# Tile addresses of the matmul operands, and a recast opening, in a two-block transformer kernel

## The chip, the cores and the metric

One core of a Trainium2 chip runs one program. The metric is the device time of one execution in microseconds (us). The kernel before: 2402.47 us, median of 3 runs (2400.74 to 2403.3). Engines are called PE (TensorE, products), DVE (VectorE), ACT (ScalarE), POOL (GpSimd) and SP (SyncE, which only issues transfers here).

## The reference

Two blocks on one sequence of T = 256 tokens, width 2048, all in float32:

```
xn = rmsnorm(x, norm_mix);  y = xn @ w_in                     # 2048 -> 7520 columns
mixed = concat(gated_delta_heads(y), rwkv7_heads(y))          # 8 and 16 heads, recurrent
h = x + mixed @ w_out
h = h + cross_attention(rmsnorm(h), rmsnorm(mem), wq, wk, wv, wo)
h = h + square(relu(rmsnorm(h) @ w_up)) @ w_down              # 2048 -> 8192 -> 2048
x = rmsnorm(h, norm_final)
y = x @ w_in_2;  two kinds of windowed attention, gated by silu;  y @ w_out_2
out = layer_norm(2**0.25 * x + y)
```

## The kernel before, in words

**Products.** Every float32 product is made of three products of a reduced float32 type ("fp32r"): a weight tile is split into a head (the value rounded, made by ACT at L677) and a rest (value less head, by DVE at L684), an operand likewise, and head x head, rest x head and head x rest are summed. The list `BLOCKS` holds the dense layers in order, as blocks of 512 weight columns (the first, "lora", has 384), each in 8 halves of 256 weight rows. SP loads a megabyte (two halves) at a time into one of four slots `weights_raw`, in the order of the blocks (`sync_stream`); heads go into a ring of four `weights_head`, rests over the raw slot into `weights_rest`. PE waits for a half's rest and then does 24 products (`tensor_block`). There are two kinds of block. In a *flipped* one (L717) a weight tile of 128 columns is stationary and 256 columns of the operand (1 KB of a partition's row) move past it: w_in, wk, wq, w_up, most of w_in_2. In a *plain* one (L720) 128 columns of the operand are stationary and 512 columns of weights (2 KB) move past: wv, w_out, wo, w_down, w_out_2, two blocks of w_in_2's eight in each part.

**Operands.** Four pairs of tiles (head and rest) hold the left-hand side: `operand` (first input projection, mem's k and v, w_out, wo, w_in_2, w_out_2), `second_operand` (wq and w_up), `mlp_hidden` (w_down); which block reads which is `operand_of`. All tiles are laid one behind another by `Room.take`, rounded up to 32 bytes; the first starts at byte 16,512 of each partition. Slots, rings and operand rows are multiples of 1 KB.

**Order.** PE, ACT, DVE and POOL each run a program whose order in the mixers and the second attention is written out in `ORDER`: a string of letters with repeats, each letter the next step of one chain (`b` a piece of the block stream, six products in a flipped block; `g` and `r` steps of the two recurrent mixers; `s` splits, `k` copies out of PSUM). So the stream of dense products is cut by short chains of small products that wait for ACT, DVE and POOL.

**Opening.** SP issues x (2 MB in one transfer), all constants, some 20 parameter rows, and then the weight stream. ACT squares the two token halves of x, POOL makes the scale, DVE two diagonal matrices of it. PE first waits for all parameter rows, transposes them (L2271), makes a bias table (L1080), and then turns x by products with the diagonals (`tensor_turn`, L819) in eight pairs of column tiles; ACT makes the heads (L828), DVE the rests (L839), all pairs, then both split the first four halves of weights, and lora begins once the last pair's rest is made.

Of the kernel before, what the change touches and what calls it, by code (L numbers as in the profile page):

```python
# [167 lines left out]
def pieces(b):  # L168
# [16 lines left out]
            "26bg17bg13b2r75br6br3br2br2br5brbrbr2br3br7brbr2brbr2brbrb2rbr2br2brbr3brbr3br5b2r24br2b2r25br10br4b"  # L185
            "r4br2bgr2g5brb2g3bgbrbrgbgr2bgrgbgrbgrbg2bgrbgrg2bgbrbrbg2rbg2brbg2bgr2gbgrbrbgbrbr2br2bg2rb3g6bg2bg"
            "rbgb2r8bgbg2bg8bgbgbg2bg4bgbgrbg2bg7bg2bg2bg2bgb2gbg2bg6br3bgbr4b3gr3br2g5bgr4bg4bg2bgrbrgbrgbrgbrgb"
            "rgbrgbrgbrgbrgb2rgbrgbrgbr2grbgrbgbr2brbg2b2r2b3g8b2g2brg2r9brg2bgbg2br2bgbr3bgrgbr3bgrbrgbrgbrgbrgb"
            "rbrgbrgbrgbrgbr2gb2rgrbrgbr2br2brbr2brb2rg4b3gbrb2r3br2gbgrbgrgbg2bgrgbrg3brgbrg2brgbrgbrgbrbrgbrgbr"
            "gbrgbr2gb2rgrbrgbr2br2brbr2brb2rg4b3g3br2b2r3bg5bgbrg3bgbgbgr2bgbgbrg2brgbrg2bgbrgbrgbrgbr2brg2brgbr"  # L190
            "gbr2gbrgbrgbrb2rbrg2br2brgr2gbrbr2brb2r2g2bg2bgbrgbgb2rgbg4brg3bg2br2bgbrbg2brg2br2bgbrgbrgbrgbrg2br"
            "2gbrgbrgbrbr2brbgbr2b2r3gbrbrbrbrbrgbrgbrg2rbg2bgbgrb2rgbg2bgbrgbgbgbrgbgr2brgbrg2brgbrgbr2gbrgbrgbr"
            "2brgbrbrbrbrb2rbrbrbrbrbrbrbrb2r5br14b"
        ),
        "scalar": (
            "sk6sksk2g3srsgsr2sksk7sksk7sksks3rsrs4r2s3r2srkryskyrys2ysyrsyrys3rsr2sksk2ysr2ysysysysyr2sksk2ysysy"
            "2rsrsysyrysyskysk2y2rs2yrgysyg2rysgrgrs5gs2rgsgrgrsgkgrskygyrysy2gy2rsygrygygs2g2sgr2grs3gs2gkysk2ys"
            "ygsg2ysysygsg3rsrgsgrk2rsk2ys2gysygygsy2gysygr2sgs2grkrsky2g2y2gysygrs2ygsyg2rsgrgrsgrgrs2g3r2gs2gkg"
            "sksr3gsrs5g2s4rs2gs3rkrs3kgs3rgs2rgrgsr2grsgr2g2rgrsg2srkgrs2kg2kg3k3rkrgk4gk4rk3g3rsgrsrgrgsr2grsgr"
            "2g2rgrsg2srkgrs3k2gsgsg3rgsr2gs2g2rs2rgsg3rgskrgrs3kr2gsr2grgsgrg2rsrgs2gsgr3grgs2gsg3rkrs3kgs4rsgs3"  # L200
            "rgsr2grgsr2grgsrgsrkgs3k2rgrg2s3gsgrsrgsgsg2rsrkrgs3kgs4rg2s2r2gsrgsr2gsr2gsrks3krsrs2rsr3srsrks3k2s"
            "o2so2sosks3ko"
        ),
        "vector": (
            "4sk4sgrsr2srgsrgsrg19srsrs6rs5rs5rs4rsrsyr2ys2ysyrsyrsyrsrs2rs2rsrysyrysyrysyry2sy2rs2rs2rsy2rsyrysy"
            "r2sysyrysys5rsry3rsry3rsy4rsys3r2gr2gsgs3grsgrgsrgygsyrygyrysygysyg2rsr2g2rgsgr2gs4r2g2rgsgrsrygygys"
            "ygsysygysygsrg3rsgrsg6rsysygysygysygysy2gs2rg3rsg2rgrsg3rs4gsy2ry2rgsy3gsysgrsgrgrsgrgrsg2rgrsr2gr2g"
            "sr2gs4r2gsrgrgs3rsrgrgrsr2g2rs7rsrg4rs3rgs4rgsrgrsgrgrsrgrgsrgrgrsrgrsrgrg4rsrkrk3rgr2kr2gkg2rk7rkgr"
            "grgrkrg2rg2rg4rsgsrgrsgrgrsrgrgsrgrgrsrgrsrgrg4rs3rgrgsrgrsrgs3rgrgrgs4rgrgs3rg3rsrg4rgsgrsrgsrgrs2g"
            "r3gsg3rsr2grgrgs6r3grgs2rg3rsrg2rs7rsrg4rsrg2rs4rgsgrsrgrs2gr2gsgrgsr2grsgrsrgrsr4g4rs3rsrg3rs2rgs2r"  # L210
            "gs7rgs6rs2rgs2rg2r2srgsr3gsgrsgrsr2s2rs2rs2rs4rs2rs3rsrso2so2so2so"
        ),
        "gpsimd": (
            "12rgr2grgrgr2gr3gr5grg2r2gr2grgrgrgr3grgrg2r2g2rg3rgr2grg2r3g2rg3rgr2gr3g2r2g5r3gr3grg2rg5r4gr3grg6r"
            "g2r"
# [4 lines left out]
            "3wa14wa5wa2wa2wa7wa5wa2wa2wca7wcwa5wcwa9wc2wa13w"  # L220
        ),
        "tensor": (
            "84ba8baba2b2a38baba3b2a11b2a2b2a11baba3ba31ba8baba2b2a38baba3b2a11b2a2b2a11baba3ba31bca9bcbc3b2c7bab"
            "a2b2a30bcbc3bc11b2a2ba42bca9bcbc3b2c12ba4ba2b2a10bc2b2c6ba2baba42b"
# [3 lines left out]
            "sksks2cscscasas2a2sk2sk2scscscscaskskas2a14sksks2csocscsoasasoaskask2sc2scscsca2sasasaso17s"  # L228
# [4 lines left out]
            "csasakok6s2k6s2k2s2k2s3k2s6k"  # L233
# [95 lines left out]
class Room:  # L329
# [5 lines left out]
    def take(self, name, *shape, dt=F32):  # L335
# [31 lines left out]
class Program:  # L367
# [21 lines left out]
    def tiles(self, room):  # L389
        take = room.take  # L390

        at = room.at
        self.raw = [take(f"weights_raw{j}", P, SLOT_K, COLS) for j in range(SLOTS)]
        room.at = at
        self.rest = [take(f"weights_rest{j}", P, SLOT_K, COLS, dt=F32R) for j in range(SLOTS)]
        self.head = [take(f"weights_head{k}", P, HALF_K, COLS, dt=F32R) for k in range(RING)]
        self.operand = take("operand_head", P, KT, T, dt=F32R), take("operand_rest", P, KT, T, dt=F32R)
        self.cst = take("constants", P, N_CONST)
        self.par = take("parameters", P, 2 * P)
# [23 lines left out]
        self.rows = take("parameter_rows", P, 2, P)  # L423
# [14 lines left out]
        self.second = take("second_operand_head", P, KT, T, dt=F32R), take("second_operand_rest", P, KT, T, dt=F32R)  # L438
# [7 lines left out]
        self.hid = [take("mlp_hidden_" + x, P, KT, T, dt=F32R) for x in ("head", "rest")]  # L446
# [76 lines left out]
    def semaphores(self):  # L523
# [9 lines left out]
        self.x_in, self.c_in, self.rows_in, self.tables_in = (  # L533
            arrivals(x + "_arrived") for x in ("x", "constants", "rows", "tables"))
# [12 lines left out]
        self.turned = marks("parameters_turned", "rows")  # L547
        self.par_in = marks("parameters_kept", "par")
# [86 lines left out]
    def sync_stream(self, first, last):  # L635
        sp = self.sp
        for l in range(first, last):
            yield l
            block, slot = BLOCKS[OF_HALF[2 * l]], l % SLOTS
            part = 2 * l - block.half  # L640
# [7 lines left out]
            if block.cols == COLS:  # L648
                sp.dma_start(self.raw[slot][:, :, :],
                             w[rows, block.col:block.col + COLS].rearrange("(k p) n -> p k n", p=P)) \  # L650
                    .then_inc(*self.weights_arrived[slot].inc())
                continue

            sp.dma_start(self.raw[slot][:, :, 0:LORA],
                         w[rows, LORA_COL:LORA_COL + LORA].rearrange("(k p) n -> p k n", p=P)) \
                .then_inc(*self.weights_arrived[slot].inc())
            sp.dma_start(self.raw[slot][:, :, LORA:3 * P],
# [3 lines left out]
    def half_tiles(self, n):  # L661

        cols = BLOCKS[OF_HALF[n]].cols
        rows = slice(n % 2 * HALF_K, (n % 2 + 1) * HALF_K)
        return (self.raw[n // 2 % SLOTS][:, rows, 0:cols], self.head[n % RING][:, :, 0:cols],
                self.rest[n // 2 % SLOTS][:, rows, 0:cols])
# [118 lines left out]
    def scalar_squares(self, u, x):  # L785
        for t in range(NT):
            if t:
                self.act.wait_ge(*self.n_act.at("sq0", u))
            self.act.activation(self.junk[:, :], x[:, t, :], ACT.Square, accum_out=self.ss[:, t:t + 1]) \
# [16 lines left out]
    def tensor_turn(self, u, x):  # L806

        self.pe.wait_ge(*self.n_dve.at("scale", u))
        for pair in range(KT // 2):
            bank = self.ps[2 + pair % 6]  # L810
            if pair == 5:
# [1819 lines left out]
```

## Time and profile before

| | |
|---|---|
| median of 3 runs | 2402.47 us |
| profiled execution | 2405.77 us, span 2404.5 us |
| PE busy | 2360.4 us (98%), 18612 products |
| DVE, ACT, POOL busy | 1374.0, 1067.1, 162.3 us |
| transfers | 414.77 MB, mean 172 GB/s |
| mean granted PE clock | 0.996 |

"Span" runs from the first to the last instruction of the profiled execution. A row of the groups by line gives the number of instructions, their busy time and the mean time of one (products overlap, and their ends are modelled, so the pace of a stretch is read from its length by its number of products, not from the time of one). A row of the chain gives the start of a stretch of the work that ended last, its length, the line and the number of instructions. PE's granted clock is a share of 2.4 GHz.

### The profile page before, as it was taken

How to read it: one execution, taken by the hardware profiler on the slowest of the kernel's cores; microseconds unless marked ns; L12 is line 12 of the kernel's file. 1: busy time of each engine (PE TensorE's matmuls, PEld its weight loads, DVE VectorE, ACT ScalarE, POOL GpSimd, SP SyncE). 2: the span in 40 equal slices, each digit the busy share in tenths (PEclk: the TensorE clock that was granted, in tenths of full speed). 3: DMA queues.
4: the chain of work that ended last, by engine and by line, in shares of the span. 5: the costliest groups of instructions: out<-in, count | busy, mean ns of one | idle time of the engine just before them, and what ended most of it. 6: DMA issues, size and time to landing. Idle time of an engine off the chain costs nothing.

```text
span 2404.5 us, 42730 instructions
## 1 busy us (share of the span) xinstructions
PE 2360.4 (98%) x18612; PEld 2116.1 (88%) x18612; DVE 1374.0 (57%) x1985; ACT 1067.1 (44%) x1648; POOL 162.3 (7%) x199
## 2 busy tenths in 40 slices
PE   6999999999999999999999999999999999999998
PEld 6999999978887788998998998998997999989886
DVE  4478776665566455445545445454445556657676
ACT  5444444444444345444443443443444444445452
POOL 0010212111211000000010010000000000000000
PEclk9999999999999999999999999999999999999999
DMA  6545445533443476445655665555555555565653
GB/s 227 177 140 176 144 143 161 168 102 105 145 134 129 142 266 225 143 140 179 224 185 186 191 192 183 188 192 188 184 189 175 184 184 184 177 200 170 179 180 122
DMA packets 233208, 414.77 MB, mean 172 GB/s; under 512 B 28402, under 2 KB 49397, under 8 KB 231861
## 3 DMA queue, kind: packets, MB, share of 16 engines
q1 hardware_dynamic: 213708, 385.39, 50.4%
q10 hardware_dynamic: 19312, 26.65, 3.2%
q8 instruction: 146, 2.39, 0.4%
q14 instruction: 42, 0.34, 0.0%
HBM read 401.43 MB, written 18.44 MB: 175 GB/s over the span
## 4 chain that ended last, share of the span: by engine, by line
PE 94%; DVE 3%; ACT 1%; DMA 1%; issue 1%; SPq 0%; POOL 0%; ACTq 0%; DVEq 0%
PE bank L717 47%; PE bank L720 32%; PE bank L1565 1%; PE bank L1575 1%; PE bank L1572 1%; PE bank L2001 1%; PE bank L2017 1%; PE bank L1892 1%; PE bank L2009 1%; PE bank L1276 1%; PE bank L1908 1%; PE bank L1270 1%; ACT weights_head L677 1%; DMA weights_raw<-in_mlp_w_up_dram 1%; PE bank L1548 1%
## 5 line engine op out<-in xcount | busy, mean ns | idle before, releaser
L684 DVE TENSOR_TENSOR weights_rest<-weights_raw,weights_head 128x1024 fp32r<-128x1024 f32 (+1 forms) x696 | 848.3, 1225 | 692.0 <-ACT weights_head L677 690.8
L677 ACT ACTIVATE weights_head<-weights_raw 128x1024 fp32r<-128x1024 f32 (+1 forms) x696 | 735.2, 1057 | 1017.8 <-PE bank L717 556.3
L717 PE MATMUL bank<-operand_head,weights_head 128*128 128x256 f32 x1968 | 585.4, 297 | 4.2 <-DVE weights_rest L684 2.7
L717 PE MATMUL bank<-operand_rest,weights_head 128*128 128x256 f32 x1968 | 556.8, 283 | 0.0
L717 PE MATMUL bank<-operand_head,weights_rest 128*128 128x256 f32 x1968 | 556.7, 283 | 0.0
L717 PEld LDWEIGHTS bank<-operand_head,weights_head 128*128 128x128 f32 x1968 | 376.7, 191 | 25.5 <-issue 9.9
L717 PEld LDWEIGHTS bank<-operand_rest,weights_head 128*128 128x128 f32 x1968 | 377.4, 192 | 0.6
L717 PEld LDWEIGHTS bank<-operand_head,weights_rest 128*128 128x128 f32 x1968 | 376.8, 191 | 0.0
L717 PE MATMUL bank<-second_operand_head,weights_head 128*128 128x256 f32 x1280 | 359.3, 281 | 0.2 <-DVE second_operand_rest L917 0.2
L717 PE MATMUL bank<-second_operand_rest,weights_head 128*128 128x256 f32 x1280 | 357.3, 279 | 0.0
L717 PE MATMUL bank<-second_operand_head,weights_rest 128*128 128x256 f32 x1280 | 357.1, 279 | 0.0
L720 PE MATMUL bank<-weights_head,operand_head 128*128 128x512 f32 x640 | 256.1, 400 | 1.2 <-DVE h L779 0.6
L720 PE MATMUL bank<-weights_head,operand_rest 128*128 128x512 f32 x640 | 249.6, 390 | 0.0
L720 PE MATMUL bank<-weights_rest,operand_head 128*128 128x512 f32 x640 | 249.6, 390 | 0.0
L717 PEld LDWEIGHTS bank<-second_operand_head,weights_head 128*128 128x128 f32 x1280 | 240.6, 188 | 0.9 <-issue 0.4
L717 PEld LDWEIGHTS bank<-second_operand_rest,weights_head 128*128 128x128 f32 x1280 | 240.6, 188 | 0.4
L717 PEld LDWEIGHTS bank<-second_operand_head,weights_rest 128*128 128x128 f32 x1280 | 240.6, 188 | 0.0
L720 PE MATMUL bank<-weights_head,mlp_hidden_head 128*128 128x512 f32 x512 | 202.7, 396 | 0.0
L720 PE MATMUL bank<-weights_head,mlp_hidden_rest 128*128 128x512 f32 x512 | 202.5, 396 | 0.0
L720 PE MATMUL bank<-weights_rest,mlp_hidden_head 128*128 128x512 f32 x512 | 202.5, 395 | 0.0
L720 PEld LDWEIGHTS bank<-weights_head,operand_head 128*128 128x128 f32 x640 | 120.2, 188 | 30.5 <-issue 4.0
L720 PEld LDWEIGHTS bank<-weights_head,operand_rest 128*128 128x128 f32 x640 | 120.1, 188 | 25.7
(390 smaller groups left out, 2359.8 us busy)
## 6 DMA issues: line engine op xcount, KB each, us to landing
weights_raw<-in_w_in_dram SPq DMA_DIRECT2D x120, 1024.0 KB, 5.3
weights_raw<-in_mlp_w_up_dram SPq DMA_DIRECT2D x64, 1024.0 KB, 5.2
weights_raw<-in_mlp_w_down_dram SPq DMA_DIRECT2D x64, 1024.0 KB, 5.1
weights_raw<-in_w_out_dram SPq DMA_DIRECT2D x32, 1024.0 KB, 5.2
weights_raw<-in_xattn_wk_dram SPq DMA_DIRECT2D x16, 1024.0 KB, 6.3
weights_raw<-in_xattn_wv_dram SPq DMA_DIRECT2D x16, 1024.0 KB, 5.3
weights_raw<-in_xattn_wq_dram SPq DMA_DIRECT2D x16, 1024.0 KB, 5.1
weights_raw<-in_xattn_wo_dram SPq DMA_DIRECT2D x16, 1024.0 KB, 5.1
```

What stands on the lines that cost most here:

```text
L677: self.act.activation(head, raw, ACT.Copy).then_inc(self.head_made, 1)
L684: self.dve.tensor_tensor(rest, raw, head.bitcast(F32), ALU.subtract).then_inc(self.rest_made, 1)
L717: m = pe.matmul(bank[:, o:o + T], w[:, k, c * P:(c + 1) * P], x[:, kt, :], **kw)
L720: m = pe.matmul(bank[:, :], x[:, kt, g * P:(g + 1) * P], w[:, k, :], **kw)
L1270: m = pe.matmul(b1[r, i * C:(i + 1) * C], self.level[l % 2][r, i, :], self.xq[r, 0, i, :], start=True, stop=True)
L1276: pe.matmul(b2[r, i * C:(i + 1) * C], self.xq[r, 1, i, :], self.yy[r, i, :], start=True, stop=True)
L1548: m = pe.matmul(bank[halves[s], (2 * i + kind) * P:(2 * i + kind + 1) * P], x[c, cols], ar[c, i, :, halves[s]], start=True, stop=True)
L1565: m = pe.matmul(bx[r, n * C:(n + 1) * C], self.lvr[l % 2][r, n, :], self.xr[r, n, :], start=True, stop=True)
L1572: pe.matmul(by[r, n * C:(n + 1) * C], self.qr[r, n, :], self.yr[r, n, :], start=True, stop=True)
L1575: m = pe.matmul(by[r, (4 + n) * C:(5 + n) * C], self.yr[r, n, :], self.qr[r, n, :], start=True, stop=True)
L1892: m = pe.matmul(b0[:, i * T:(i + 1) * T], self.qh[:, c, i * P:(i + 1) * P], self.xk[:, n * (XD // P) + c, :], start=c == 0, stop=c == XD / ...
L1908: m = pe.matmul((b2, b3)[c // 2][:, (c % 2) * T:(c % 2 + 1) * T], self.xv[:, k, at:at + P], self.e_T[:, k, :], start=k == 0, stop=k == NT - 1)
```

## The change

`Room.take` learns to start a tile at a given distance past a multiple of 256 bytes. The weight and operand tiles start at a multiple of 256 and get 64 bytes more; of each there are two views, one at its start and one 64 bytes on. The views 64 on of `operand` (called `moved`) serve the first input projection, wk, wv and w_in_2; w_out, wo and w_out_2 keep the view at 0. Flipped blocks and those on `mlp_hidden` use weights at 0; plain blocks whose operand is `moved` use weights 64 on. `second_operand` starts 64 past a multiple of 256, `mlp_hidden` at one.

The opening: norm_mix's rows and the identity come first on SP, then x in two transfers by token half, the first two megabytes of weights, the other constants, and the parameter rows. PE transposes norm_mix alone, turns six pairs, and begins lora; the last two pairs come ahead of lora's halves 1 and 2, the parameter transposes and the table ahead of half 3. Each half of lora waits for its own pair's rest. ACT and DVE take a weight split after every second pair; DVE's parameter copy and tables come behind them, ACT's store of the tables later. The strings of `ORDER` are written anew.

```diff
@@ Room
+    def take(self, name, *shape, dt=F32, past=None):
+        if past is not None:
+            self.at += (past - self.at) % 256
@@ tiles
+        raw = [take(f"weights_raw{j}", P, SLOT_K * COLS + 16, past=0) for j in range(SLOTS)]
...
+        head = [take(f"weights_head{k}", P, HALF_K * COLS + 16, dt=F32R, past=0) for k in range(RING)]
+        both = [take("operand_" + x, P, KT * T + 16, dt=F32R, past=0) for x in ("head", "rest")]
+        place = lambda x, on, n: x[:, on:on + x.shape[1] - 16].rearrange("p (k n) -> p k n", n=n)
+        self.raw, self.rest, self.head = ({on: [place(x, on, COLS) for x in tiles] for on in (0, 16)}
+                                          for tiles in (raw, rest, head))
+        self.operand, self.moved = ([place(x, on, T) for x in both] for on in (0, 16))
...
+        self.second = (take("second_operand_head", P, KT, T, dt=F32R, past=64),
+                       take("second_operand_rest", P, KT, T, dt=F32R, past=64))
...
+        self.hid = [take("mlp_hidden_" + x, P, KT, T, dt=F32R, past=0) for x in ("head", "rest")]
@@ blocks
+    def weights_on(self, b):
+        return 0 if BLOCKS[b].flip or BLOCKS[b].hidden or self.operand_of(b) is not self.moved else 16
     def operand_of(self, b):
         if BLOCKS[b].hidden:
             return self.hid
-        return self.second if B_Q <= b < B_WO or B_MLP <= b < B_IN2 else self.operand
+        if B_Q <= b < B_WO or B_MLP <= b < B_IN2:
+            return self.second
+        return self.operand if B_OUT <= b < B_MLP or b >= B_OUT2 else self.moved
@@ sync_program
-        sp.dma_start(self.x_nat[:, :, :], self.x_tok).then_inc(*self.x_in.inc())
-        sp.dma_start(self.cst[:, :], t["consts"]).then_inc(*self.c_in.inc())
+        sp.dma_start(self.mix_rows[:, :], t["norm_mix"][0].rearrange("(n c) -> n c", c=P)).then_inc(*self.first_in.inc())
+        sp.dma_start(self.cst[:, 0:P], t["consts"][:, 0:P]).then_inc(*self.first_in.inc())
+        for i in range(NT):
+            sp.dma_start(self.x_nat[:, i, :], self.x_tok[:, i, :]).then_inc(*self.x_in[i].inc())
+        run(self.sync_stream(0, 2))
+        sp.dma_start(self.cst[:, P:], t["consts"][:, P:]).then_inc(*self.c_in.inc())
@@ tensor_program
+        pe.wait_ge(self.first_in.sem, 32)
+        pe.transpose(self.ps[3][:, 0:KT], self.mix_rows[:, :], self.c("ident")[0:KT, 0:KT]).then_inc(*self.turned.inc("mix"))
+        for pair in range(6):
+            if pair == 1:
+                pe.wait_ge(*self.par_in.at("mix"))
+            self.tensor_turn(pair)
@@ tensor_stream
-        yield from self.tensor_block(B_LORA, {0: rests(0)})
+        yield from along(self.tensor_block(B_LORA, {half: self.n_dve.at(f"r{half}") for half in range(8)}),
+                         {1: lambda: self.tensor_turn(6), 2: lambda: self.tensor_turn(7), 3: self.tensor_parameters})
+    def tensor_parameters(self):
+        self.pe.wait_ge(self.rows_in.sem, 16 * (len(PAR) + 3))
+        self.pe.wait_ge(self.c_in.sem, 16)
+        self.pe.wait_ge(*self.n_dve.at("r6"))
+        for a in range(2):
+            m = self.pe.transpose(self.ps[2][:, a * P:(a + 1) * P], self.rows[:, a, :], self.c("ident"))
+        m.then_inc(*self.turned.inc("rows"))
+        self.pe.wait_ge(*self.n_dve.at("r5"))
+        self.tensor_tables()
@@ vector_program
+        self.vector_diagonals(0)
+        for pair in range(KT // 2):
+            self.vector_rests(pair)
+            if pair % 2 == 0:
+                self.vector_split(pair // 2)
+        dve.wait_ge(*self.turned.at("rows"))
+        dve.tensor_copy(self.par[:, :], self.ps[2][:, 0:2 * P]).then_inc(*self.par_in.inc("par"))
+        self.vector_tables()
```

## Rows read from the trace of the kernel before

**Rows 1.** The page: busy time by engine; the chain that ended last.

```profile
PE 2360.4 (98%) x18612; PEld 2116.1 (88%) x18612; DVE 1374.0 (57%) x1985; ACT 1067.1 (44%) x1648; POOL 162.3 (7%) x199
...
PE 94%; DVE 3%; ACT 1%; DMA 1%; issue 1%; SPq 0%; POOL 0%; ACTq 0%; DVEq 0%
```

**Rows 2.** Waits of TensorE, whole run: us in total, times, longest.

```profile
PE bank L2271 <- DMA a_log_dt_bias<-in_gdn_dt_bias_dram: 15.0, 1, 15.0
...
PE bank L971 <- DVE operand_rest L996: 2.2, 2, 1.8
```

**Rows 3.** The page (5), groups by line: count; busy us, mean ns of one.

```profile
L717 PE MATMUL bank<-operand_head,weights_head 128*128 128x256 f32 x1968 | 585.4, 297 | 4.2 <-DVE weights_rest L684 2.7
...
L717 PE MATMUL bank<-second_operand_head,weights_head 128*128 128x256 f32 x1280 | 359.3, 281 | 0.2 <-DVE second_operand_rest L917 0.2
...
L720 PE MATMUL bank<-weights_head,mlp_hidden_head 128*128 128x512 f32 x512 | 202.7, 396 | 0.0
```

**Rows 4.** The chain in order of time, whole run: start us, us, what.

```profile
1337.65 89.60 PE bank L717 x768
1427.25 89.60 PE bank L720 x384
...
1965.22 27.55 PE bank L717 x228
...
2033.93 21.80 PE bank L720 x96
...
2186.39 21.79 PE bank L717 x180
```

**Rows 5.** Windows: stretch, us, busy time by engine, TensorE clock granted, DMA share, GB/s.

```profile
836.00:945.00 109.00, 108.73 (x492) 89.91 (x491) 61.06 (x64) 53.99 (x69) 0.00 (x0) 1.00 0.75 255
1338.00:1427.00 89.00, 89.00 (x766) 89.00 (x765) 44.16 (x40) 40.63 (x45) 7.40 (x7) 1.00 0.61 190
...
31.00:34.00 3.00, 2.59 (x12) 2.59 (x13) 2.96 (x4) 1.51 (x3) 0.00 (x0) 0.50 0.98 399
```

**Rows 6.** Timeline, all engines, opening: start us, us, what.

```profile
9.56 1.91 ACT L789 ACTIVATE junk<-x 128x2048 bf16<-128x2048 f32 x1 [6.08 <-DMA x<-in_x_dram]
...
14.05 0.70 POOL L797 TENSOR_TENSOR rstd<-square_sums,minus_half 128x2 f32<-128x2 f32 x1
...
15.63 1.89 PE L1080 MATMUL bank<-dilated,t_bias 32*16 32x512 f32 x2
15.74 0.42 DVE L2522 COPY parameters<-bank 128x256 f32<-128x256 f32 x1 [15.74 <-PE bank L2271]
...
18.16 0.46 DVE L803 TENSOR_SCALAR diagonals<-constants,rstd 128x128 f32<-128x128 f32 x2
...
18.68 10.02 PE L819 MATMUL bank<-diagonals,x 128*128 128x128 f32 x64 [1.16 <-DVE diagonals L803]
...
30.41 3.55 DVE L684 TENSOR_TENSOR weights_rest<-weights_raw,weights_head 128x768 fp32r<-128x768 f32 x4
...
31.79 0.41 PE L717 MATMUL bank<-operand_rest,weights_head 128*128 128x256 f32 x1
...
34.13 0.41 PE L717 MATMUL bank<-operand_head,weights_head 128*128 128x256 f32 x1
```

**Rows 7.** Timeline of TensorE in the mixers, one piece of six products.

```profile
417.30 0.39 PE L717 MATMUL bank<-operand_head,weights_head 128*128 128x256 f32 x1
417.52 0.28 PE L717 MATMUL bank<-operand_rest,weights_head 128*128 128x256 f32 x1
...
418.00 0.28 PE L717 MATMUL bank<-operand_head,weights_rest 128*128 128x256 f32 x1
```

**Rows 8.** DMA issues of the opening: KB each, median us to landing.

```profile
x<-in_x_dram SPq DMA_DIRECT2D x1, 2048.0 KB, 8.8
```

**Rows 9.** The chain in order of time, opening.

```profile
18.68 6.46 PE bank L819 x32
...
31.41 18.85 PE bank L717 x144
```

More of the change, by code:

```diff
@@ L531, in semaphores @@
         self.bank_read = [nc.alloc_semaphore(f"product_bank{g}_read") for g in range(2)]
-        self.x_in, self.c_in, self.rows_in, self.tables_in = (
-            arrivals(x + "_arrived") for x in ("x", "constants", "rows", "tables"))
+        self.x_in = [arrivals(f"x{t}_arrived") for t in range(NT)]
+        self.first_in, self.c_in, self.rows_in, self.tables_in = (
+            arrivals(x + "_arrived") for x in ("first", "constants", "rows", "tables"))
         self.tables_out, self.copied = arrivals("tables_stored"), arrivals("tables_copied")
@@ new lines, in scalar_heads, with vector_rests @@
+    def scalar_heads(self, pair):
+        self.act.wait_ge(*self.n_pe.at(f"t{pair}"))
+        for c in range(2):
+            ct = 2 * pair + c
+            i = self.act.activation(self.moved[0][:, ct, :], self.ps[2 + pair % 6][:, c * T:(c + 1) * T], ACT.Copy,
+                                    scale=self.mix_gain[:, ct:ct + 1])
+        i.then_inc(*self.n_act.inc(f"h{pair}"))
+    def vector_rests(self, pair):
+        self.dve.wait_ge(*self.n_act.at(f"h{pair}"))
+        for c in range(2):
+            ct = 2 * pair + c
+            i = self.dve.scalar_tensor_tensor(out=self.moved[1][:, ct, :], in0=self.ps[2 + pair % 6][:, c * T:(c + 1) * T],
+                                              scalar=self.mix_gain[:, ct:ct + 1], in1=self.moved[0][:, ct, :].bitcast(F32),
+                                              op0=ALU.mult, op1=ALU.subtract)
+        i.then_inc(*self.n_dve.inc(f"r{pair}"))
@@ L985, in scalar_mem @@
                 ct = 2 * pair + k
-                i = self.act.activation(self.operand[0][:, ct, :], self.ps[pair % 2][:, k * T:(k + 1) * T], ACT.Copy,
+                i = self.act.activation(self.moved[0][:, ct, :], self.ps[pair % 2][:, k * T:(k + 1) * T], ACT.Copy,
                                         scale=self.pcol("norm_mem", ct))
@@ L2255, in sync_program @@
         around = BLOCKS[B_IN2].half // 2
[L2256 removed]
+        run(self.sync_stream(2, around))
         walk(ORDER["attention"]["sync"], w=self.sync_stream(around, HALVES // 2), a=self.first_pairs(self.sync_pair),
@@ L2520, in vector_program @@
         dve = self.dve
+        dve.wait_ge(*self.turned.at("mix"))
+        dve.tensor_copy(self.mix_gain[:, :], self.ps[3][:, 0:KT]).then_inc(*self.par_in.inc("mix"))
+        dve.wait_ge(*self.par_in.at("mix"))
+        self.vector_diagonals(0)
+        for pair in range(KT // 2):
+            self.vector_rests(pair)
+            if pair % 2 == 0:
+                self.vector_split(pair // 2)
         dve.wait_ge(*self.turned.at("rows"))
```

164 lines of the change are left out of this document (63 added, 101 removed).

## The prediction

> **What bounds the kernel now.** I read the page first: TensorE is busy 98% of the span and 94% of the chain that ended last is its own work [rows 1]. Then its waits: apart from the opening (15.0 us until the last parameter row lands) each line of them comes to less than 4 us over the whole run, the first of the mixers to 2.2 us [rows 2]. So the kernel ends when TensorE has worked off its products, and what counts is the time from one product to the next. The counts come from the groups by line [rows 3], the time per product from long unbroken stretches of the chain [rows 4]:
> - flipped products (256 columns of an operand move past a weight tile) on `second_operand`: 89.60/768 = 116.67 ns.
> - the same shape on `operand`: (27.55 - 21.79)/(228 - 180) = 120.0 ns (the difference of two rows takes the last product's tail out).
> - plain products (512 columns of weights move past an operand tile) on `operand`: 21.80/96 = 227.1 ns; on `mlp_hidden`: 89.60/384 = 233.33 ns.
>
> Same instructions, same clock, two prices each. What differs is the tiles' place. By the code's allocation weights and operand start 128 bytes past a multiple of 256, second operand and hidden 160 past. I call the moving tile's start less the stationary tile's, modulo 256, the offset: 0 for flipped on `operand` (120.0), +32 for flipped on `second_operand` (116.67), 0 for plain on `operand` (227.1), -32 for plain on `mlp_hidden` (233.33). Over the bare 106.7 and 213.3 ns (half of what a product takes at the lower clock: (34.13 - 31.79)/11 = 213 ns for 256 columns at a granted 0.50, thus 1.2 GHz [rows 5, 6]) these are 13.3, 10.0, 13.8 and 20.0 ns: a series -32, 0, +32 that falls 20, 13.5 or so, 10.
>
> **The change part by part.** It puts every flipped product at +64 and every plain one at 0, and recasts the opening.
>
> *Plain products on hidden* go from -32 to 0, an offset whose price the trace has: 3 x 512 = 1536 products x (233.33 - 227.1) = 9.6 us. Nothing else is late there: DVE and ACT work half of the stretch or less [rows 5].
>
> *Flipped products* go to +64, which no product of this shape has in the trace, so it is bounded: below by 107 ns, half of the lower-clock interval; above by the dearest offset seen, 20 ns over the bare time: 126.7 ns. The nearest rows are the +32 one (116.67) and the trend of the three (-6.2, then -3.3 ns a step); its last step taken once more gives 113.3 ns. I take 113.3, and keep 107 and 126.7 for the range. The Trainium skill (TensorE: Matmul & The Clock Gate, Back-to-back issue gap) gives N/2.4 + 2.5 ns for a product alone, 109.2 ns here; no long stretch of these rows comes down to that, and by it the total below would be 2308 us.
>
> How many are reached: 3 x 1968 = 5904 on `operand`, of them 12 blocks x 192 = 2304 in the second input projection, 144 in the first (lora) block, the other 3456 in mixers and wk. By its string the order of the mixers breaks the stream into 275 runs (274 after), often of one piece of 6, that of the second projection into 49 (48 after), so the new strings as such cost nothing; the first interval of a run is 0.22 us whatever follows, and the next ones average 0.12 [rows 7]. I count 3456 - 275 = 3181 intervals at 119 ns (a little under 120, since short runs begin below it) and 2304 - 49 = 2255 at 120.0. On `second_operand` 3 x 1280 = 3840 at 116.67.
> Mixers 3181 x 5.7 = 18.1; second projection 2255 x 6.67 = 15.0; second operand 3840 x 3.33 = 12.8 us.
> In the mixers a piece of 6 gets 34 ns shorter, and each of the short chains of small products behind it waits for ACT or DVE to answer; if all 275 runs gave all of it back, that were 9.4 us. Today's waits there are few [rows 2], so the answers come with some slack: I take 4 us back.
>
> *DMA and splits.* A megabyte of weights feeds 48 flipped products: 48 x 113.3 = 5.4 us, 193 GB/s. Today it is 190 GB/s at a share of 0.61, and 255 at 0.75 in another stage [rows 5]: covered. Aligned destinations may make transfers and splits faster or slower, which no row shows; DVE is busy 44 of 89 us there and ACT 41, so splits would have to take twice their time before TensorE waited for them, and from there on each per cent more is 0.9 us for every 89.
>
> *Opening.* Today x arrives whole at 9.5 (8.8 us after issue [rows 8]), ACT squares both halves, POOL ends the scale at 14.75, but DVE reaches the diagonals only at 18.16, behind the parameters and the tables, and TensorE turns x from 18.68; it then takes until 31.4 before lora begins, because rests and first splits are all made ahead, and until 50.26 for lora, its first 14 products or so at the lower clock (granted 0.50, after 2.7 us in which TensorE stood still) [rows 5, 6, 9].
> After: SP issues norm_mix's rows and 64 KB of constants ahead of x, two issues of 0.5 us, so the second half of x lands at about 10.2 (bounds 9.5 and 11.0: nothing, or three issues); the first half's squares are done by then. Both squares and POOL's scale take 5.19 today (9.56 to 14.75); without the first square, 1.91 and its 0.1 of pause, that is 3.2, the diagonals 0.5: TensorE turns from 13.9. Six pairs are 48 products: 32 took 6.46, and the 32 behind them (10.02 - 6.46)/32 = 0.111 each, so 22.2 [rows 6, 9]. The first half needs only pair 0's rest and split 0, long made. Then TensorE alone: a half 18 x 0.12 = 2.16; after halves 1 and 2 begin the two pairs left (0.9 each, some 0.1 for each switch), ahead of half 3 two transposes and the tables (1.2, half of the 2.5 us that they took from 15.0 to 17.52 out of a standstill; 2.5 is the bound). The sum 22.2 + 8 x 2.16 + 2.0 + 1.2 = 42.7.
> The waits that this adds: TensorE waits at half 3 for the parameter rows and the constants, with all later products behind it; SP issues these rows some 3.5 us later than now, so the last lands near 18.5 instead of 15, well ahead of 31. DVE then waits for those transposes with the splits of half 4 on behind it: from about 31.3 the copy and tables take 2.4 (15.74 to 18.16) and a rest 0.9, so half 4 can begin at 34.8 instead of 34.3: 0.5 us. The tables' store to memory, moved down ACT's queue, is first read some 48 weight loads later and costs nothing. Lora ends at about 43.2 instead of 50.3: 7 us. Bounds: 9 (x as early as today, no stall), 3 (x late, half of lora at the lower clock, DVE's stall doubled).
>
> **Sum:** 9.6 + 18.1 - 4 + 15.0 + 12.8 + 7 = 58.5 us. The profiled execution took 2405.77 us (span 2404.5 and 1.3 around it): 2347.3. The median of the runs is 3.3 below the profiled one: 2344 us.
>
> **The rivals.** One nanosecond of the flipped interval is 3181 + 2255 + 3840 = 9276 of them: 9.3 us.
> 1. *+64 is no better than +32* (116.67): the series has flattened, as its steps shrink (6.2, then 3.3). Mixers 3181 x 2.33 - 2 = 5.4, second projection 7.5, second operand 0, with 9.6 and 7: 29.5 us, 2373.
> 2. *The series turns behind +32*, and +64 costs what 0 does (120): second operand loses 12.8, the rest gains 9.6 and 7: 2399. For it: a series that comes round must rise again. Against: a period of 64 bytes is excluded, as -32 and +32 cost 20 and 10.
> 3. *Slower: +64 collides as -32 does* (20 ns over bare, 126.7). The place is every flipped product. Mixers 3181 x 7.7 = 24.5, second projection 15.1, second operand 38.5 lost; 16.6 gained: +61.5, 2464. It decides from 120.1 ns on (16.6 us spread over the 9276 intervals from their present prices). For it: with a period of 96 bytes -32 and +64 are one place, and the dearest offset lies somewhere outside the three. Against: it falls through all three known offsets.
> 4. *Addresses do nothing* and the prices go with something else, so that only the opening moves: 2395. Against it: one shape at two steady prices, split exactly by tile, twice [rows 4]. The Trainium skill (the same page, Step-by-step: what each phase is for) says that TensorE reads the moving operand and the next weights through two independent ports, and that the one takes no bandwidth from the other, which speaks for this rival; the rows disagree.
> 5. *Nearly no collision left*, midway between the lower bound and the forecast, 110 ns: mixers 28.6 - 6, second projection 22.6, second operand 25.6, with 16.6: 87.4, 2315. For it: the series still falls at its end. Against: it would have to fall faster again.
>
> **Chances.** Forecast (112 to 115 ns) 0.43; rival 1 0.26; rival 2 0.09; rival 3 0.10; rival 4 0.05; rival 5 0.07. The range runs from 1 ns beyond rival 5 (9 us under its 2315) to rival 2 and an opening 1 us worse, 2305 to 2400; that leaves out rival 3 and the edges, about 0.15. The forecast's own: 2344 plus or minus 12 (1 ns of interval, and the opening's bounds). A change under 0.2%, 4.8 us, could not be told from none here. Faster: forecast, rivals 1, 4 and 5, and a ninth of 2: 0.82. Same: the rest of rival 2, less a point: 0.07. Slower: rival 3 and a point for new waits: 0.11.
>
> **What would show it.** The chain's long stretches: L717 x768 in the MLP at 87.0 us instead of 89.60 (113.3 ns), the same price on `operand`, and L720 on hidden at 87.2 instead of 89.60. A flipped price above 120 makes the prediction wrong in sign; 116.67 puts it on rival 1. Opening: first L717 near 22 us, lora's last near 43, DVE waiting for TensorE's parameter transposes about 31. In the mixers, waits of TensorE that sum to more than 10 us would mean that the shorter pieces gave their gain back.

## The result, and the profile after

The changed kernel takes 2377.92 us, median of 5 runs (2376.51 to 2382.51), beside 2402.80 for the kernel before (2400.74 to 2404.18): ratio 0.9901, interval 0.9888 to 0.9915. It is 24.9 us faster; 58.5 was forecast. The profiled executions are 2405.77 and 2377.69 us, 28.1 apart, because that of before lies 3.0 above its median.

The page after answers to [rows 1, 3]: busy time, the chain by engine, then groups with their count, busy us and mean ns.

```profile
PE 2338.5 (98%) x18613; PEld 2104.9 (89%) x18613; DVE 1373.3 (58%) x1986; ACT 1064.9 (45%) x1648; POOL 159.6 (7%) x199
...
PE 95%; DVE 3%; ACT 1%; issue 1%; DMA 0%; POOL 0%; SPq 0%; ACTq 0%; DVEq 0%; POOLq 0%
...
L734 PE MATMUL bank<-second_operand_head,weights_head 128*128 128x256 f32 x1280 | 359.7, 281 | 0.0
...
L737 PE MATMUL bank<-weights_head,mlp_hidden_head 128*128 128x512 f32 x512 | 199.6, 390 | 0.0
```

TensorE is still the chain. The flipped line is now L734 (L717 before), the plain one L737 (L720). The group on `second_operand` did not move (359.3 before, 359.7 after); that on `mlp_hidden` lost 3.1.

The chain in order of time, whole run, after (start us, us, what) answers to [rows 4]:

```profile
1320.92 90.45 PE bank L734 x768
1411.38 87.08 PE bank L737 x384
...
1885.82 21.47 PE bank L734 x180
...
1942.93 27.05 PE bank L734 x228
...
2010.09 21.82 PE bank L737 x96
```

Read as in the prediction, flipped products at +64 cost 90.45/768 = 117.77 ns on `second_operand` (116.67 before at +32) and about the same on `operand`: (27.05 - 21.47)/48 is 116, from start to start inside both stretches it is 117.78, and the mean over the whole second projection is 117.45 (119.82 before), as two runs of 54 products there and some short ones go at 113.3. Plain products on hidden cost 87.08/384 = 226.77 (233.33 before).

Where the time went, by when the k-th dense product starts in the two traces. To the 336th, behind the opening: 5.9 us gained (10.4 where lora begins, 8.5 at its last product, 6.4 one product later). Mixers and wk, to the 3600th: 7.9. From there to the end of the MLP, the 10128th: 7.5. Second projection and what is behind it: 6.3 (5.6 and 0.6). Together 27.6.

The opening after, the chain in order of time, answers to [rows 9]:

```profile
13.15 8.12 PE bank L835 x48
...
29.42 0.23 PE bank L2351 x2
29.68 0.42 DVE parameters L2560
...
33.02 2.40 PE bank L734 x18
35.51 1.06 ACT weights_head L688
36.56 1.90 ACT junk L808 x2
38.49 1.21 ACT junk L808
...
40.49 0.96 ACT weights_head L688
41.48 3.50 DVE weights_rest L695 x3
```

And the timeline of the same stretch: two rows of ACT, then two of TensorE (the bracket is the idle time ahead of a row and what ended it):

```profile
38.49 1.91 ACT L808 ACTIVATE junk<-mem 128x2048 bf16<-128x2048 f32 x1
...
40.40 2.94 ACT L688 ACTIVATE weights_head<-weights_raw 128x1024 fp32r<-128x1024 f32 x3
...
41.49 0.28 PE L734 MATMUL bank<-operand_head,weights_rest 128*128 128x256 f32 x1
43.96 0.36 PE L734 MATMUL bank<-operand_head,weights_head 128*128 128x256 f32 x1 [2.19 <-DVE weights_rest L695]
```

TensorE turns x from 13.15 (18.68 before), starts lora's last product at 41.49 and the next one 2.5 us later, 2.2 of them standing still: ACT squares mem (L808, 36.6 to 40.4) before it splits the next block's weights, so DVE's rest comes late.

### The profile page after: what moved, and what is told of

Same layout as the page of the kernel before. It is cut to its first block, busy times and chain, and to the rows that moved or that the text cites. A ratio compares the mean times of both kernels' runs of the same rounds, so it can differ in the third digit from the quotient of the medians.

```text
span 2376.4 us, 42745 instructions
## 1 busy us (share of the span) xinstructions
PE 2338.5 (98%) x18613; PEld 2104.9 (89%) x18613; DVE 1373.3 (58%) x1986; ACT 1064.9 (45%) x1648; POOL 159.6 (7%) x199
## 4 chain that ended last, share of the span: by engine, by line
PE 95%; DVE 3%; ACT 1%; issue 1%; DMA 0%; POOL 0%; SPq 0%; ACTq 0%; DVEq 0%; POOLq 0%
PE bank L734 48%; PE bank L737 32%; PE bank L1578 1%; PE bank L1588 1%; PE bank L1585 1%; PE bank L2014 1%; DVE weights_rest L695 1%; PE bank L2030 1%; ACT weights_head L688 1%; PE bank L1905 1%; PE bank L2022 1%; PE bank L1921 1%; PE bank L1289 1%; PE bank L1283 1%; PE bank L1561 1%
## 5 line engine op out<-in xcount | busy, mean ns | idle before, releaser
L734 PE MATMUL bank<-operand_head,weights_head 128*128 128x256 f32 x1968 | 578.5, 294 | 4.1 <-DVE weights_rest L695 2.2
L734 PE MATMUL bank<-operand_head,weights_rest 128*128 128x256 f32 x1968 | 548.8, 279 | 0.0
L734 PE MATMUL bank<-operand_rest,weights_head 128*128 128x256 f32 x1968 | 548.7, 279 | 0.0
L734 PEld LDWEIGHTS bank<-operand_head,weights_head 128*128 128x128 f32 x1968 | 369.2, 188 | 26.0 <-issue 10.7
L734 PEld LDWEIGHTS bank<-operand_rest,weights_head 128*128 128x128 f32 x1968 | 369.7, 188 | 0.5
L734 PEld LDWEIGHTS bank<-operand_head,weights_rest 128*128 128x128 f32 x1968 | 369.5, 188 | 0.0
L734 PE MATMUL bank<-second_operand_head,weights_head 128*128 128x256 f32 x1280 | 359.7, 281 | 0.0
L734 PE MATMUL bank<-second_operand_rest,weights_head 128*128 128x256 f32 x1280 | 357.5, 279 | 0.0
L734 PE MATMUL bank<-second_operand_head,weights_rest 128*128 128x256 f32 x1280 | 357.1, 279 | 0.0
L737 PE MATMUL bank<-weights_head,operand_head 128*128 128x512 f32 x640 | 256.2, 400 | 1.2 <-DVE h L796 0.6
L737 PE MATMUL bank<-weights_head,operand_rest 128*128 128x512 f32 x640 | 249.7, 390 | 0.0
L737 PE MATMUL bank<-weights_rest,operand_head 128*128 128x512 f32 x640 | 249.6, 390 | 0.0
L734 PEld LDWEIGHTS bank<-second_operand_head,weights_head 128*128 128x128 f32 x1280 | 240.4, 188 | 0.6
L734 PEld LDWEIGHTS bank<-second_operand_head,weights_rest 128*128 128x128 f32 x1280 | 240.3, 188 | 0.0
L734 PEld LDWEIGHTS bank<-second_operand_rest,weights_head 128*128 128x128 f32 x1280 | 239.7, 187 | 0.4
L737 PE MATMUL bank<-weights_head,mlp_hidden_head 128*128 128x512 f32 x512 | 199.6, 390 | 0.0
L737 PE MATMUL bank<-weights_head,mlp_hidden_rest 128*128 128x512 f32 x512 | 199.3, 389 | 0.0
L737 PE MATMUL bank<-weights_rest,mlp_hidden_head 128*128 128x512 f32 x512 | 199.2, 389 | 0.0
L737 PEld LDWEIGHTS bank<-weights_head,operand_head 128*128 128x128 f32 x640 | 120.1, 188 | 30.5 <-issue 3.2
L737 PEld LDWEIGHTS bank<-weights_head,operand_rest 128*128 128x128 f32 x640 | 120.1, 188 | 25.7
```

The costliest lines, as they stand in the source:

```text
L734: m = pe.matmul(bank[:, o:o + T], w[:, k, c * P:(c + 1) * P], x[:, kt, :], **kw)
L737: m = pe.matmul(bank[:, :], x[:, kt, g * P:(g + 1) * P], w[:, k, :], **kw)
```

## The experiments

Theory A, after the result: the pace of a product is set by the offset, and the forecast's series was carried one step too far. Rivals: the price goes with the tile or the block and not with the offset; or what the trace calls a price at +64 is something that the new opening or order brought.

**Every offset in steps of 16 bytes.** The MLP comes in four quarters, each of four blocks of w_up (flipped, "up") and four of w_down (plain, "down"). Up block i of the 16 runs at 64 - 16 i, down block i at 16 i.

```diff
+        if B_MLP <= b < B_IN2:
+            turn, c = divmod(b - B_MLP, 8)
+            return 4 * (4 * turn + c % 4)
+        if B_IN2 <= b < B_OUT2 and BLOCKS[b].flip:
+            return 8
```

> The changed kernel, with the weights of the 16 up blocks and the 16 down blocks of the MLP at 16 i bytes past a multiple of 256 (i = 0 to 15, one each); operands stay (second at 64, hidden at 0). So up block i is a flipped stretch at offset 64 - 16 i, down block i a plain one at 16 i. The flipped blocks of the second input projection go to +32. Theory A (the offset modulo 256 alone sets the price): up block 0 costs 117.8 ns a product as in the changed kernel, up block 2 (+32) 116.7, block 4 (0) 120.0; down block 0 226.75, down block 14 (-32) 233.3; second projection 116.7. Other offsets show whether anything is near 113. Theory B (the distances between the tiles, which the change also altered, set the price): the +32 blocks stay at 117.8 and the 0 block is not 120. Whole kernel: A within 10 us of 2378, as dear and cheap offsets mix.

2387.33 us (one run). Chain in order of time; each row of 768 or 384 is four blocks at four offsets:

```profile
1233.92 88.82 PE bank L742 x384
1322.75 91.08 PE bank L739 x768
...
1502.59 90.15 PE bank L739 x768
...
1682.43 91.46 PE bank L739 x768
```

By block (mean distance of one start to the next over its 192 flipped or 96 plain products, without breaks, ns; each offset is entered once):

| offset | 0 | 16 | 32 | 48 | 64 | 80 | 96 | 112 |
|---|---|---|---|---|---|---|---|---|
| flipped | 119.9 | 120.0 | 116.7 | 116.7 | 117.8 | 118.1 | 120.0 | 118.3 |
| plain | 227.0 | 231.6 | 233.4 | 233.3 | 229.0 | 231.0 | 233.4 | 231.1 |

| offset | 128 | 144 | 160 | 176 | 192 | 208 | 224 | 240 |
|---|---|---|---|---|---|---|---|---|
| flipped | 120.0 | 120.0 | 117.3 | 118.8 | **113.35** | 117.8 | 118.4 | 118.3 |
| plain | 233.3 | 233.3 | 234.2 | 233.4 | 233.2 | 234.6 | 233.2 | 234.2 |

The same tiles change price with the offset alone, and the prices known from before come back at 0, +32 and, for plain products, -32 (224). With one entry for each offset there is no series here: +16 and +96 run at 120.0, +48 at 116.7. Plain products have their best place at 0. For flipped ones 113.35 appears, at 192, which is -64.

**The opening and the new strings alone**, all offsets as in the kernel before.

```diff
-        self.operand, self.moved = ([place(x, on, T) for x in both] for on in (0, 16))
+        self.operand, self.moved = ([place(x, on, T) for x in both] for on in (0, 0))
...
-        return 0 if BLOCKS[b].flip or BLOCKS[b].hidden or self.operand_of(b) is not self.moved else 16
+        return 0
```

(`second_operand` and `mlp_hidden` 32 past.)

> The changed kernel with all tiles placed so that the offsets are those of before (0 and +32 for flipped, 0 and -32 for plain products); opening and ORDER as changed. Theory A: it keeps the opening's gain and loses the offsets': by the trace of the change the first product of the main blocks comes 5.9 us earlier at the 336th, hidden gives 10, second takes 4, mixers and second projection some 11 through 2.2 ns each: so about 2378 + 17 = 2395, 6 to 9 us under before. Rival (new order of the mixers, not the offset, gives the gain in the mixers): 2388 or less, as 7 us of the mixers stay.

2396.69 us, ratio 0.9976 (0.9968 to 0.9985): 6.3 faster than its kernel before (2403.03). The rival, 2388 or less, fell. By the start of the k-th product 5.3 us are gained in the opening and 1.6 in the mixers and wk: the new strings alone are worth something there.

**The addresses alone**, in the kernel before with its own opening and strings.

```diff
-        self.hid = [take("mlp_hidden_" + x, P, KT, T, dt=F32R) for x in ("head", "rest")]
+        self.hid = [take("mlp_hidden_" + x, P, KT, T, dt=F32R, past=0) for x in ("head", "rest")]
...
+    def weights_on(self, b):
+        return 0 if BLOCKS[b].flip or BLOCKS[b].hidden or self.operand_of(b) is not self.moved else 16
```

> The kernel before with nothing changed but the tiles' places and views. Theory A: hidden -10, flipped on operand -2.2 ns x 5400 = -12, second operand +1.1 x 3840 = +4: about 2403 - 18 = 2385. Rival (the offsets' gain in the mixers is given back in waits of the old order): 2391, as some 6 us of the mixers are lost.

2385.28 us, ratio 0.9922 (0.9909 to 0.9936): 17.8 faster. 6.3 + 17.8 = 24.1 of the whole change's 24.9: the parts add up, and the price at +64 is there without the new opening.

**All flips at -64.**

```diff
-        return 0 if BLOCKS[b].flip or BLOCKS[b].hidden or self.operand_of(b) is not self.moved else 16
+        return 16 if BLOCKS[b].flip else 0
```

(`operand`, `moved` and `second_operand` at 0.)

> The changed kernel with the offset of all flipped products turned from +64 to -64 (192): operands, second and hidden at multiples of 256, the weights 64 on for flipped blocks; plain ones stay at 0. Theory A (the offset modulo 256 sets the price; the scan has 113.35 ns at 192 against 117.8 at 64): 3840 x 4.4 = 17, second projection 2255 x 4.2 = 9.5, mixers 3181 x 4 = 13 less up to 4 of new waits: 38 us less than the changed kernel, about 2340. Rival 1 (the mixers' answers are late once the pieces get shorter, so their gain is given back): 2351. Rival 2 (192 was cheap only for that one block's places, weights 128 and operand 64 past): 2365 or more.

2365.57 us, ratio 0.9851 (0.9836 to 0.9866): better than the changed kernel by 12, but far from 2340. The chain in order of time:

```profile
1153.75 70.97 PE bank L734 x624
...
1311.78 90.45 PE bank L734 x768
...
1489.30 90.45 PE bank L734 x768
...
1666.82 90.45 PE bank L734 x768
```

The first up quarter runs at 70.97/624 = 113.7 ns and the other three at 117.77, with the same tiles at the same offset. So offset alone does not set the price: Theory A is too small. The timeline shows the change of pace inside one block (TensorE, start us, us):

```profile
1140.16 0.28 PE L734 MATMUL bank<-second_operand_head,weights_rest 128*128 128x256 f32 x1
...
1141.22 0.28 PE L734 MATMUL bank<-second_operand_head,weights_rest 128*128 128x256 f32 x1
1141.34 1.03 PE L877 MATMUL bank<-constants,h 128*128 128x128 f32 x8
1142.13 0.37 PE L734 MATMUL bank<-second_operand_head,weights_head 128*128 128x256 f32 x1
...
1143.03 0.28 PE L734 MATMUL bank<-second_operand_rest,weights_head 128*128 128x256 f32 x1
...
1145.75 0.28 PE L734 MATMUL bank<-second_operand_rest,weights_head 128*128 128x256 f32 x1
```

Before eight small products (L877) break the stream: (1141.22 - 1140.16)/9 = 118 ns. Behind them: (1145.75 - 1143.03)/24 = 113.3. Theory B: an offset has more than one steady pace, the stream falls into one of them where it is entered, and keeps it until something breaks it.

**Mem's squares later on ACT**, by five splits, to take away the standstill behind lora.

```diff
-            "3sk2sk3s2k2gsrsgr5sksk7s
+            "3sk5s3k2gsrsgr5sksk7s
...
-        yield "mem"
-        act.wait_ge(self.mem_in.sem, 16)
-        self.scalar_squares(1, self.mem_nat)
```

(The three lines come back in the loop over the blocks, once block 0's splits and copies are through; TensorE's gates come four pieces later.)

> The changed kernel with ACT's squares of mem moved behind five more weight splits and the two copies of lora, and TensorE's second gate step four pieces later. Theory A (TensorE's 2.5 us of standstill behind lora, and the 2 us that are lost in the block after it, come from those squares standing ahead of three splits on ACT): the first block starts 2 us earlier, the kernel ends 1 to 3 us earlier, 2376. Rival (the gates wait for the same squares, so the standstill only moves from the splits to the gates): no difference or up to 2 us later.

2383.83 us, ratio 0.9923 (0.991 to 0.9935): 6 us slower than the changed kernel. Waits of TensorE, whole run (us, times, longest):

```profile
PE bank L1523 <- DMA rw_g_end<-in_rwkv_g_dram: 2.9, 1, 2.9
PE bank L1129 <- DVE gdn_scalars L1176: 1.8, 1, 1.8
PE bank L734 <- ACT lora L779: 1.7, 1, 1.7
```

The theory fell. The first product behind lora comes only 0.4 us earlier: with the squares gone it waits for ACT's copies of lora out of PSUM (1.7). The squares then stand ahead of the gates and of a load that ACT's queue issues, and TensorE waits for both (1.8 and 2.9). In the changed kernel's trace these two waits are 0.4 and nothing. That the squares stand in the way is read from the trace; that moving them helps is refuted for this place.

**Offsets in steps of 4 bytes**, up blocks from 160 to 220, down blocks from -32 to +28.

```diff
-            return 4 * (4 * turn + c % 4)
+            i = 4 * turn + c % 4
+            return 40 - i if BLOCKS[b].flip else (i - 8) % 64
```

> The scan in steps of 4 bytes: up block i at offset 160 + 4 i (192 is block 8), down block i at 4 (i - 8) (0 is block 8). Theory A (the price changes by lines of 16 or 32 bytes): neighbours within such a line have one price, 113.3 on some side of 192. Theory B (192 is a single lucky value): 188 and 196 cost 116 or more. Plain: 226.7 only at 0, or over a line beside it.

2385.0 us (one run). Flipped: 113.4 to 113.5 at 168, 180, 192 and 204, and between 117.8 and 120.0 at the twelve others. So neither theory: 188 and 196 cost 118.3 and 119.5, but 192 is not the only cheap value. Plain: 226.9 at 0, 227.8 to 239.9 elsewhere. Each block is one entry only, and at 160 this run has 118.3 where the first scan had 117.3.

**The entry changed, at -64 and its neighbours.** The first quarter's last down block at -4; third quarter's flips at -52, fourth's at -76.

```diff
+            return (16, 16, 13, 19)[turn] if BLOCKS[b].flip else 63 if (turn, c) == (0, 7) else 0
+        if B_IN2 <= b < B_OUT2 and BLOCKS[b].flip:
+            return 22
```

> The flips-at-minus-64 kernel with four offsets set by block of the MLP. The last down block of the first quarter is at -4 instead of 0; the second quarter's up blocks stay at -64; the third quarter's are at -52 (204), the fourth's at -76 (180), both behind plain products at 0; the second projection's flips are at -88 (168). Theory (the price hangs on the offset and on how the stretch is entered: behind plain products at -4 or 112 the flips at 192 ran at 113.35 ns, behind those at 0 at 117.78): the second quarter's up stretch comes to 113.4 instead of 117.78, its last down block to 228.9 instead of 226.9. Rival (it is the place in the program that decides, the first quarter cheap and the later ones dear): 117.78 stays. For 204 and 180 behind plain products at 0 no run says: 113.4 if these offsets have one pace however entered, 117.8 or more if the entry decides for them too. Second projection at 168: mean 113.5 to 118 (114.7 at -64). Time: 2365.6 - 3.4 for the second quarter, and - 3.4 for each of the other two that comes to 113.4: 2355 to 2366 by the theory, 2366 by the rival.

2364.91 us (one run). The chain in order of time, up stretches:

```profile
1312.10 90.46 PE bank L739 x768
...
1489.63 92.16 PE bank L739 x768
...
1668.85 87.06 PE bank L739 x768
```

The plain block at -4 does not bring the cheap pace: 117.8, so that guess at what makes the entry was wrong. -52 now runs at 92.16/768 = 120.0, where the fine scan had 113.4: a second offset with two paces. -76 runs at 113.36, as in the scan, but behind a different stretch. The second projection, at -88 here, averages 116.3 (114.8 at -64).

**The entry changed, at +64.** The last down block of the first three quarters at -4, +12 and 112.

```diff
+            return (63, 3, 28, 0)[turn] if c == 7 else 0
```

> The changed kernel, flips at +64 everywhere, with the last down block of the first three quarters at another offset than 0: -4, +12 and 112. Theory (the entry picks one of two paces, and +64 has the cheap one as -64 has): at least one of the second to fourth up stretches comes to 113.4 instead of 117.78; each that does gives 768 x 4.4 = 3.4 us less, and the three moved down blocks cost 96 x (2.0 + 2.1 + 4.3) = 0.8 us: 2368 to 2376. Rival (+64 has the one pace, 117.78, however it is entered, and the forecast's 113.3 was not to be had there): all three stay at 117.8, and the time is 2377.9 + 0.8 = 2378.7.

2378.19 us (one run), and all three up stretches stay:

```profile
1319.97 90.45 PE bank L737 x768
...
1497.72 90.45 PE bank L737 x768
...
1675.67 90.45 PE bank L737 x768
```

For these stretches that fits the rival, that +64 has one pace. The same trace refutes it in wq, the four flipped blocks on `second_operand` ahead of the MLP. One row of the chain there, first of this run, then of the first scan, whose program is the same up to this point:

```profile
988.76 12.25 PE bank L737 x108
...
988.87 12.73 PE bank L739 x108
```

From start to start these are 113.34 and 117.78 ns; the fine scan and the next experiment, again the same program up to here, have 117.78 too. So +64 has both paces, and which one a stretch takes can differ from one execution to the next.

**A lead block.** In each quarter the first up block at -76, then three at -64 (first two quarters) or +64 (last two).

```diff
+        if B_MLP <= b < B_IN2 and BLOCKS[b].flip:
+            turn, c = divmod(b - B_MLP, 8)
+            return 35 if c == 0 else (32, 32, 0, 0)[turn]
```

> The changed kernel, but in each quarter of the MLP the first up block's flips are at -76, and the other three up blocks behind it at -64 (first two quarters) or +64 (last two). Theory (a pace is taken at the entry and kept as long as nothing breaks the stream): all three blocks at -64 run at 113.34 behind a block at that pace, where they ran at 117.78 behind plain products; those at +64 do so too if +64 has that pace, and then 113.3 was to be had there. Rival (the pace belongs to offset and place, and falls back within a few products): -64 shows 117.78 and +64 shows 117.78 again behind the first block. Time: 2377.9 less 4 x 192 x 4.44 = 3.4 for the four lead blocks, less 2.6 for each quarter whose other blocks are at 113.34: 2364 if all are, 2374.5 if none.

2365.51 us (one run). The chain in order of time, up stretches of the second to fourth quarter:

```profile
1319.18 87.08 PE bank L737 x768
...
1493.34 87.08 PE bank L737 x768
...
1667.49 87.08 PE bank L737 x768
```

All three are at 113.4, and by block all that follow a lead block run at 113.34, those at +64 too. The pace is kept across a change of the offset: Theory B holds, and the rival of the last experiment falls in the MLP too. The forecast's 113.3 ns exists at +64; the changed kernel doesn't get into it in the MLP, and elsewhere only now and then.

**All flips at -76.**

```diff
-        return 0 if BLOCKS[b].flip or BLOCKS[b].hidden or self.operand_of(b) is not self.moved else 16
+        return 19 if BLOCKS[b].flip else 0
```

(`operand`, `moved` and `second_operand` at 0.)

> All flipped products at -76 (180 past), all plain ones at 0; the rest is the changed kernel. Theory (-76 has one pace, 113.34 ns, however it is entered: behind plain products at 0 in one run, behind flips at 176 in another): against the flips-at-minus-64 kernel (2365.6) the MLP's second to fourth up stretches come from 117.78 to 113.34, 3 x 768 x 4.44 = 10.2 us; the mixers' mean from 115.1 to 113.6, 3181 x 1.5 = 4.8; the second projection's from 114.8 to 113.5, 2255 x 1.3 = 2.9: 2348, and every long flipped stretch of the chain shows 113.3. Rival 1 (-76 has a dear pace too, which those two entries missed): the mixers and the second projection, with their some 300 entries, show a share of 118 or more, and the time is 2355 to 2366. Rival 2 (the mixers' chains of small products give the gain back): 113.3 throughout, but 2353 with waits of TensorE that grow by 5 us.

2349.07 us, median of 5 (2348.47 to 2350.07), ratio 0.9773 (0.976 to 0.9787): 54.2 under its kernel before, and the best of all that ran. The chain in order of time, two quarters of the MLP:

```profile
1309.23 87.06 PE bank L734 x768
1396.28 87.06 PE bank L737 x384
1483.35 87.06 PE bank L734 x768
1570.40 87.06 PE bank L737 x384
```

All up stretches are at 113.36. The second projection's mean is 113.67, 6% of its intervals at 117 or more. The mixers' is 114.88, no better than at -64 (115.07): there 26% of the intervals are at 117 or more, after some 230 entries. Most of these are no steady pace: 85% of them are among the first four behind a run's first interval, and of the 61 runs of 13 products or more 58 end at 113.3 and 3 at 120.0. So -76 is mostly entered dear and falls to the cheap pace within two to seven products, which in runs of six is most of the run. Rival 1 is right in part (-76 has a dear pace too, but rarely), the theory for the long stretches.

## Why the prediction was wrong

**The step that failed** is in the flipped products: "its last step taken once more gives 113.3 ns. I take 113.3". In the MLP 117.77 was measured, 1.1 above what +32 cost there. A price per offset was the wrong model: one offset has several steady paces, and the long stretches took a dear one. The sign was in the trace of before. Two rows of its chain, both flipped products on `second_operand`, thus at +32 (the first in wq, the second in the MLP's first up blocks; start us, us, what):

```profile
951.95 17.67 PE bank L717 x150
...
1175.02 73.04 PE bank L717 x624
```

From start to start these are 117.79 and 116.67 ns. The 96 products just ahead of the second row, in the same block, are at 117.79 too; TensorE stood still for 0.2 us between them and went on at 116.67. So the price of +32 in the prediction was one of two, and its words against rival 4, "split exactly by tile", don't hold for this tile. The changed kernel's trace has the cheap pace at +64 as well, in a run of 144 products in the mixers:

```profile
188.43 0.28 PE L734 MATMUL bank<-operand_head,weights_rest 128*128 128x256 f32 x1
...
191.15 0.28 PE L734 MATMUL bank<-operand_head,weights_rest 128*128 128x256 f32 x1
```

That is 2.72/24 = 113.3 ns. The forecast's figure is thus a real pace at +64, and 14% of the intervals in the mixers and wk and 7% of those in the second projection are at 115 or less; that the trend over three offsets led to it may be luck, since the first scan shows no series. By terms, against their forecasts:

- Second operand, +12.8 forecast: 3840 x (117.77 - 116.67) = 4.2 lost. The wrong sign, and with 17.0 us half of the error.
- Second projection, 15.0 forecast: 2211 intervals from 119.82 to 117.45, 5.2. The projection gained 5.6, and 0.6 came behind it; the 1 us left is not traced.
- Mixers, 18.1 - 4 forecast: 3124 intervals (lora's among them) from 119.58 to 117.20 are 7.4, and 7.9 was gained. Of that 1.6 are the new strings', which the prediction put at nothing. The 4 us of give-back don't show: TensorE's listed waits in this stretch sum to 4.9 us, 7.3 before and 4.2 with the new strings alone. But the pieces got shorter by far less than forecast.
- Plain products on hidden, 9.6 forecast: 1536 x (233.33 - 226.77) = 10.1. Right, in size and cause: plain products at 0 come back to this price wherever a run has them.
- Opening, 7 forecast: 5.9 (5.3 in the run with the new opening and strings alone, whose whole execution is 6.3 faster). TensorE turns x from 13.15 (13.9 forecast), lora starts at 21.0 (22.2), DVE's stall at half 4 is there, some 0.4 (0.5), and lora ends at 41.5 (43.2). What was not seen is the next thing late: ACT's squares of mem, 2.2 us of standstill right behind lora.

Of the rivals, 1 (+64 no better than +32) came nearest in time, 2373, and is wrong in its price: +64 is dearer than +32 as entered in the MLP. 4 fell with the addresses alone. 2 and 3 fell: no long stretch at +64 reached 120. 5 fell: nothing came under 113.3.

The Trainium skill (TensorE: Matmul & The Clock Gate, Step-by-step: what each phase is for) has TensorE's two SBUF reads on independent ports, of which one takes no bandwidth from the other. That would let one expect a flat map of offsets; the runs show 113.3 to 120.0 and 226.7 to 239.9 ns, and not why. The gap that the Trainium skill gives for a product alone (same page, Back-to-back issue gap), 109.2 ns here, was reached by no long stretch of any run.

**The rest of the working holds.** The kernel at -76 is a test of it, as there nearly all is at the price that the forecast took. By the start of the k-th product it gains 6.3 in the opening (7 forecast), 13.8 in the mixers and wk (14.1), 23.2 from there to the end of the MLP (9.6 + 12.8 = 22.4) and 13.9 behind (15.0): 57.2 against 58.5, up to the last dense product (54.2 by the medians of whole executions). Stretches and covers were right; one unit price, taken 9276 times, was not. The counts were a little high: of the 3181 and 2255 intervals 2991 and 2211 run at a pace, the others are mostly the first of a run, 0.22 us whatever follows by the prediction's own words; that is 1.4 us of the sum. In the mixers the agreement is partly luck: they came down to 114.88 ns instead of 113.3, the new strings gave 1.6 us, and the give-back was 0.9 us (3125 x 4.70 = 14.7 against 13.8), or up to 2.5 with the strings' share, instead of 4.

**What stays open:** what at an entry picks the pace. A break by eight small products brought the cheap one at -64 and the dear one at +64, plain products at 0 brought the dear one at either, a plain block at -4 changed nothing, and a block at -76 brought the cheap one at +64. These are single executions, and in wq the same program took either pace, so the kind of entry alone doesn't decide. What the engine does in either pace, no row shows.

## What to carry to other kernels

Where TensorE is the bound and two reads of SBUF feed it, scan the moving tile's start against the stationary one's, modulo 256 bytes, block by block in one run, and enter each offset more than once. Before a price is taken from one long stretch, look at every other stretch at that offset in the same trace: here a second pace stood in it. A trend over three offsets is no price; a steady stretch is only one of the paces that the offset has. When one unit price carries seven tenths of a forecast (41.9 of 58.5 us here), its bounds are the forecast, and the point between them wants a run, not a curve.

## What the runs showed of the hardware

- Flipped products (256 columns, 128 x 128 weights) run at steady paces between 113.3 and 120.0 ns by offset and entry at a granted clock of 1.00; plain ones (512 columns) at 226.7 only at offset 0, up to 239.9 at -12, of the offsets that ran.
- One offset has several steady paces: 113.34 and 117.78 at -64 and at +64, 116.67 and 117.79 at +32, 113.4 and 120.0 at -52 and at -76. At these paces a stream went on for hundreds of products, and over a change of the offset (behind the lead blocks). The same program took 113.34 in one execution and 117.78 in three others on the same stretch.
- At -76 each of the nine entries into long stretches in three runs, beside the scan's one, came to 113.4 to 113.7, and the blocks behind to 113.3; in the mixers most runs start at 117 to 122 and reach 113.3 within two to seven products, and 3 of 61 longer ones end at 120.0.
